# Sixteen expert tiles at fixed places, their weights by plain loads from the SP queue, in a hybrid diffusion step

## The chip, the cores and the metric

One NeuronCore of a Trainium2 chip runs one inference step, everything in float32. The metric is the device time of one execution in microseconds (us), lower is better.

## What is computed

640 tokens of width 1024 (128 context tokens and 512 latent tokens) go through one layer: a normed and modulated input projection, RWKV-7 scans in both directions, a spatially gated MLP and a convolution module, an output projection, and then a mixture of experts. The change is about the mixture of experts alone. Each token goes to 2 of 16 experts, so there are 1280 pairs of token and expert:

```python
gates = ...                                    # 2 of 16 experts for each token, softmax weights
gu = jnp.einsum('td,edf->tef', hb, lp['moe_w_gu'])      # 1024 -> 2 * 256, for each expert
g_, u_ = jnp.split(gu, 2, axis=-1)
act = jax.nn.silu(g_) * u_ * gb[..., None]
return jnp.einsum('tef,efd->td', act, lp['moe_w_down']) # 256 -> 1024
```

An expert's gate-and-up matrix is 2 MB and its down matrix 1 MB. Then y = x + gate * experts, and one final RMSNorm.

## The kernel before

The kernel is written engine by engine, and semaphores order it. After the scans (`scan_done`) each engine runs its `post_...` function. First, tile by tile over five tiles of 128 tokens, the output projection (`mix`), the second norm (`h2`), and the router's logits. `h_dram` gets the normed tokens, `sum_dram` the residual, to which experts' results are added later.

Then comes **the routing**, a long chain of small VectorE instructions (lines 1433 to 1571). It picks two experts for each token and gives each pair a slot. The slots are packed: expert e takes as many tiles of 128 slots as it needs, behind the tiles of expert e - 1. `ctile` is an expert's number of tiles, `cend` the running sum, `base` the first slot of an expert. Of these come three lists: `weight_u` (rows of the weights for each tile, VectorE's key "experts"), `token_u` (which token sits in which slot, key "tokens") and `sum_u` (key "sum_rows"). VectorE makes "experts" at line 1537, ahead of "tokens" at line 1564 and "sum_rows" at line 1571.

Semaphore waits count instructions: a wait for VectorE's key "experts" is a wait until VectorE has finished every instruction up to that one in its own order. GpSimd (POOL) waits for "experts" (line 1280) before its first fetch, and for "tokens" before the first fetch of rows.

Then come **the expert tiles**. For a tile i all of its inputs come by indirect DMA that GpSimd issues, into two buffers that take turns:

- `fetch_rows` (line 1269): 128 token rows of 4 KB, 0.5 MB
- `fetch_weights` (line 1255): gate-and-up matrix, 128 rows of 16 KB, 2 MB, into `wgu`; the buffer is free when TensorE has done "gu" of tile i - 2
- `fetch_down` (line 1262): 1 MB into `wdn`, free when "down" of tile i - 2 is done
- `add_rows` (line 1275): the tile's result, 0.5 MB, is added to rows of `sum_dram`; it waits for the add of the tile before

TensorE's order for tile i in the steady state is: `gate_up(i+1)` (line 1719), `turn_h(i+2)` (line 1708), `turn_act(i+1)` (line 1731), `down(i)` (line 1742). GpSimd's order is: rows of i + 2, gate-and-up of i + 2, down matrix of i + 1, add of i - 1.

Tiles 0 to 13 always run (`ALWAYS` is 14), 14 to 18 stand in an `If` each, on each engine, and the rest in one `If`. From the add of tile `ALWAYS - 1` on, GpSimd waits after each add until it has landed, and raises "tile_added". When all adds are in, SP loads `sum_dram` back (line 1212), ScalarE and VectorE make the final norm, and SP stores the output. `wgu` lies on the same memory as the output projection's weights (`wout`), and `wdn` in a place that is free once the scans are done. SP issues nothing between the load of `final_g` (line 1209) and line 1212.

Of the kernel before, what the change touches and what calls it, by code (L numbers as in the profile page):

```python
# [40 lines left out]
def build(nc, A, outs, counts):  # L41
# [25 lines left out]
    with ctx:  # L67
# [1025 lines left out]
        tokid = take(NT)  # L1093
        first_slot = take(CAP)
        prio16, prio4, step128, tile_no, part_no = take(NEXP), take(4), take(NT), take(CAP), take(1)
        b_router_bc = take(NEXP)
        wr_sb = take(KD * NEXP).rearrange("p (k e) -> p k e", k=KD)
        slot_no = take(P)
# [44 lines left out]


        GATHERS = [f"{n}_landed{s}" for n in ("gu", "down", "rows") for s in range(2)] + ["row_added"]
        ALWAYS, SINGLES = 14, 19

        def if_used(eng, used, i, run):
            before = dict(counts.total)
            with eng.If(used > i):  # L1150
                run()
            made = {n: v - before[n] for n, v in counts.total.items() if v != before.get(n, 0)}
            made = {n: by for n, by in made.items() if n not in GATHERS}
            if made:
                with eng.Else():
                    for n in made:
                        eng.wait_ge(counts.sem(n), before[n])
                    for n, by in made.items():
                        eng.sem_inc(counts.sem(n), by)  # L1159
# [23 lines left out]
        def post_loads(sp):  # L1183
            scan_done(sp)

            sp.wait_ge(*at("w_out_landed", "early"))
            sp.dma_start(wout[:, 5:8, :], A["w_out"][0].rearrange("(k p) n -> p k n", p=P)[:, 1:4, :]) \
                .then_inc(*up16("w_out_landed"))

            def spread(i):  # L1190

                for gi in range(2):
                    sp.dma_start(mods[:, i, gi, :], mod_dram[gi:gi + 1, i * D:(i + 1) * D].to_broadcast([P, D])) \
                        .then_inc(*up16("gate1_landed" if i == GATE1 else "mods_landed"))
            spread(GATE1)
            sp.dma_start(bc_row, A["norm2_g"].to_broadcast([P, D])).then_inc(*up16("vectors_landed"))
            sp.dma_start(wr_sb, A["w_router"].rearrange("(k p) e -> p k e", p=P)).then_inc(*up16("vectors_landed"))
            sp.dma_start(b_router_bc, A["b_router"].rearrange("(o e) -> o e", o=1).to_broadcast([P, NEXP])) \
                .then_inc(*up16("vectors_landed", "second norm"))
            for i in (SCALE2, SHIFT2, GATE2):  # L1200
                spread(i)
            for t in range(NT):
                sp.wait_ge(*at("dve_did", ("h2", t)))
                if t:
                    sp.wait_ge(*at("h2_stored", t - 1))
                sp.dma_start(sum_dram[t * P:(t + 1) * P, :], x1[:, t, :]).then_inc(*up16("sum_started"))
                sp.dma_start(h_dram[t * P:(t + 1) * P, :], h2[:, t % 2, :]).then_inc(*up16("h2_stored", t))
            sp.wait_ge(*at("dve_did", "scale2"))
            sp.dma_start(bc_row, A["final_g"].rearrange("(o e) -> o e", o=1).to_broadcast([P, D])).then_inc(*up16("vectors_landed"))
            sp.wait_ge(*at("tile_added"))  # L1210
            for t in range(NT):
                sp.dma_start(x1[:, t, :], sum_dram[t * P:(t + 1) * P, :]).then_inc(*up16(PICKS[t], t))  # L1212
            for t in range(NT):
                sp.wait_ge(*at("dve_did", ("out", t)))
                dst = outs[0][0] if t == 0 else outs[1][0, (t - 1) * P:t * P, :]
                sp.dma_start(dst, comb_rows[t]).then_inc(*up16("stored"))
# [7 lines left out]
        def post_pool(pool):  # L1224
# [12 lines left out]
            g.iota(prio16, pattern=[[-1, NEXP]], base=NEXP, channel_multiplier=0, allow_small_or_imprecise_dtypes=True) \  # L1237
                .then_inc(*up("pool_did"))
            g.iota(spare_row, pattern=[[0, 1]], base=-T, channel_multiplier=-1, allow_small_or_imprecise_dtypes=True) \
                .then_inc(*up("pool_did"))  # L1240
            g.iota(prio4, pattern=[[-1, 4]], base=4, channel_multiplier=0, allow_small_or_imprecise_dtypes=True) \
                .then_inc(*up("pool_did"))
# [40 lines left out]

            def fetches(first, end, call):
                if first == 0:
                    fetch_weights(0)
                    pool.wait_ge(*at("dve_did", "tokens"))
                    fetch_rows(0)
                    fetch_rows(1)
                    fetch_weights(1)  # L1290
                else:
                    for i in (first, first + 1):
                        call(i, fetch_rows)
                        call(i, fetch_weights)
                call(first, fetch_down)
                for i in range(first, end):
                    if i + 2 < end:
                        call(i + 2, fetch_rows)
                        call(i + 2, fetch_weights)
                    if i + 1 < end:  # L1300
                        call(i + 1, fetch_down)
                    if i > first:
                        if i == 1:
                            pool.wait_ge(*at("dve_did", "sum_rows"))
                            pool.wait_ge(*at("spare_filled"))
                            pool.wait_ge(*at("sum_started"))
                        call(i - 1, add_rows)
                call(end - 1, add_rows)
# [62 lines left out]
        def post_dve(dve):  # L1371
# [130 lines left out]
                after(("before", t))  # L1502
                v.tensor_tensor(nexp, nexp, tot[:, es], ALU.add).then_inc(*did(("prefix", t)))
            after(("prefix", NT - 1))
            s5 = steps5.rearrange("p (e j) -> p e j", e=NEXP)
            v.tensor_tensor(s5, bc(nexp, NT), step128.unsqueeze(1).to_broadcast([P, NEXP, NT]), ALU.is_gt).then_inc(*did("steps"))
            after("steps")
            v.tensor_reduce(ctile, s5, AX.X, ALU.add).then_inc(*did("expert_tiles"))
            after("expert_tiles")
# [1 line left out]
            after("expert_end")  # L1511
            v.tensor_tensor(base, cend, ctile, ALU.subtract).then_inc(*did("expert_start"))
            after("expert_start")
            v.tensor_scalar(base, base, float(P), None, ALU.mult).then_inc(*did("expert_base"))
            after("expert_base")
            v.tensor_tensor(by(prefix), by(prefix), base.unsqueeze(1).to_broadcast([P, NT, NEXP]), ALU.add).then_inc(*did("slot_all"))
            after("slot_all")
            for k, (pk, sl) in enumerate(((pick1, slots[:, 0:NT]), (pick2, slots[:, NT:2 * NT]))):
                after("picks")
# [5 lines left out]
                after(("slot_prod", k))  # L1525
                v.tensor_reduce(sl, by(prod), AX.X, ALU.add).then_inc(*did(("slot", k)))

            tc = tcmp.rearrange("p (i e) -> p i e", i=CAP)
            v.tensor_tensor(tc, bc(tile_no, NEXP), cend.unsqueeze(1).to_broadcast([P, CAP, NEXP]), ALU.is_ge).then_inc(*did("ended"))
            after("ended")  # L1530
            v.tensor_reduce(texp, tc, AX.X, ALU.add).then_inc(*did("tile_expert"))
            after("tile_expert")
            v.tensor_scalar(texp, texp, float(NEXP - 1), float(P), ALU.min, ALU.mult).then_inc(*did("expert_row"))
            after("expert_row")
            v.tensor_scalar(texp, texp, part_no, None, ALU.add).then_inc(*did("expert_rows"))
            after("expert_rows")
            v.tensor_copy(weight_u, texp).then_inc(*did("experts"))
            v.tensor_copy(used_i, cend[:, NEXP - 1:NEXP]).then_inc(*did("used"))

            after(("slot", 1))  # L1540
# [28 lines left out]
            v.tensor_tensor(spare, spare, ps[5][:, 0:CAP], ALU.add).then_inc(*did("sum_row"))  # L1569
            after("sum_row")  # L1570
            v.tensor_copy(sum_u, spare).then_inc(*did("sum_rows"))
            v.tensor_tensor(mods[:, GATE2, 1, :], mods[:, GATE2, 1, :], mods[:, GATE2, 0, :], ALU.subtract).then_inc(*did("slot_gate"))

            def gate_rows(i):
# [56 lines left out]
        def post_pe(pe):  # L1631
# [79 lines left out]
            def gate_up(i):  # L1711
                s = i % 2
                pe.wait_ge(*at("act_did", ("turn_h", i)))
                pe.wait_ge(*at("dve_did", ("turn_h", i)))
                pe.wait_ge(*at(f"gu_landed{s}", i))
                if i >= 2:
                    pe.wait_ge(*at("dve_did", ("gu", i - 2)))
                for c in range(KD):
                    x = T_.matmul(ps[2 + s][:, :], hT[:, s, c, :], wgu[:, s, c, :], start=(c == 0), stop=(c == KD - 1))  # L1719
                x.then_inc(*did(("gu", i)))  # L1720
# [13 lines left out]
            def down(i):  # L1734
                s = i % 2
                pe.wait_ge(*at("dve_did", ("turn_act", i)))
                pe.wait_ge(*at(f"down_landed{s}", i))
                if i:
                    pe.wait_ge(*at("dve_did", ("down", i - 1)))
                for hf in range(2):  # L1740
                    for c in range(2):
                        x = T_.matmul(ps[5 + hf][:, :], actT[:, s, c * P:(c + 1) * P], wdn[:, s, c, hf * 512:(hf + 1) * 512],  # L1742
                                      start=(c == 0), stop=(c == 1))
                x.then_inc(*did(("down", i)))
# [485 lines left out]
```

## Time and profile before

| | |
|---|---|
| time of the runs | 1003.32, 1003.51, 1006.74 us; median 1003.51 us |
| profiled execution, its own time | 1004.32 us |
| its span, from first to last instruction | 1002.6 us |
| TensorE (PE) busy | 797.8 us, 80% of the span |
| VectorE busy | 500.7 us, 50% |
| GpSimd busy | 141.4 us, 14% |
| mean granted clock of TensorE | 0.878 of full speed |

Busy shares are means over the span. The expert tiles run from about 743 to 980 us of the span.

### The profile page before, as it was taken

To read this page: it belongs to the slowest core of one execution; us is meant where nothing else is said; L and a number is where in the kernel's file an instruction comes from. 1 tells how busy PE (TensorE), PEld (TensorE's weight loads), DVE (VectorE), ACT (ScalarE), POOL (GpSimd) and SP (SyncE) were. 2 spreads that over 40 slices of the span, in tenths; PEclk is the share of its full clock that TensorE was granted. 3 is DMA by queue.
4 is the path that set the end of the run, shared out by engine and by line. 5 is a ranking of instruction groups with operands and counts; after the bars stand their busy time and mean duration, and the time that the engine had idled before them with its cause. 6 is when DMAs were issued, how large, how long until landed. Compare 5 with 4: busy or idle time off the path is not lost. (4 is left out here: it accounts for less than half of the span.)

```text
span 1002.6 us, 18024 instructions
## 1 busy us (share of the span) xinstructions
PE 797.8 (80%) x7510; PEld 497.2 (50%) x7510; DVE 500.7 (50%) x1054; ACT 263.9 (26%) x561; POOL 141.4 (14%) x136
## 2 busy tenths in 40 slices
PE   3579999999943627979699993999539999999940
PEld 3345455655532416767587871455424445444410
DVE  1220027576354898989989751342542333333322
ACT  2221013131236244556544630010100001000003
POOL 3000000000005030220210000000022433333220
PEclk9679999999976767979879895999659999999985
DMA  7951044063101000010000009511148999999855
GB/s 277 338 218 53 31 168 168 1 252 118 52 21 55 2 1 3 3 29 3 7 4 3 9 9 353 202 49 77 64 163 344 341 356 357 346 367 360 273 104 217
DMA packets 42329, 145.32 MB, mean 145 GB/s; under 512 B 5999, under 2 KB 8566, under 8 KB 37366
## 3 DMA queue, kind: packets, MB, share of 16 engines
q0 software_dynamic: 10368, 75.50, 21.9%
q1 hardware_dynamic: 31878, 68.63, 19.1%
q8 instruction: 62, 1.02, 0.4%
q14 instruction: 21, 0.17, 0.1%
HBM read 125.22 MB, written 19.43 MB: 144 GB/s over the span
## 5 line engine op out<-in xcount | busy, mean ns | idle before, releaser
L2172 PE MATMUL banks<-arena 128*128 128x512 f32 x304 | 157.4, 600 | 0.0
L1719 PE MATMUL banks<-arena 128*128 128x512 f32 x288 | 129.2, 602 | 1.1 <-ACT arena L1343 1.1
L2171 PEld LDWEIGHTS banks<-arena 128*128 128x128 f32 x304 | 57.9, 193 | 73.4 <-issue 71.5
L1719 PEld LDWEIGHTS banks<-arena 128*128 128x128 f32 x288 | 55.5, 193 | 71.1 <-issue 69.5
L1742 PE MATMUL banks<-arena 128*128 128x512 f32 x144 | 65.1, 595 | 1.6 <-DVEq L1159 1.6
L1591 DVE TENSOR_TENSOR arena<-arena,banks 128x256 f32<-128x256 f32 x18 | 7.6, 421 | 111.4 <-ACT arena L1349 105.6
L2051 DVE TENSOR_TENSOR arena<-arena 128x641 f32<-128x641 f32 x15 | 12.4, 827 | 99.6 <-ACT arena L1916 99.6
L2171 PE MATMUL banks<-arena 128*128 128x128 f32 x304 | 59.9, 279 | 1.5 <-ACT arena L201 1.5
L1349 ACT ACTIVATE arena<-banks 128x256 f32<-128x256 f32 x18 | 6.9, 384 | 180.6 <-PE banks L1719 180.6
L775 DVE TENSOR_TENSOR arena<-arena 128x30 f32<-128x30 f32 (+14 forms) x120 | 52.3, 436 | 4.1
L2041 DVE SCALAR_TENSOR_TENSOR arena<-arena 128x640 f32<-128x640 f32 x60 | 49.7, 877 | 0.0
L772 DVE TENSOR_TENSOR arena<-arena 128x30 f32<-128x30 f32 (+14 forms) x120 | 45.7, 381 | 2.7
L2172 PEld LDWEIGHTS banks<-arena 128*128 128x128 f32 x304 | 46.7, 194 | 0.0
L541 POOL MEMSET arena<- 128x2560 f32 x1 | 2.2, 2231 | 290.8 <-ACT catBC L211 290.8
L1606 DVE SCALAR_TENSOR_TENSOR arena<-banks,loraT,arena 128x512 f32<-128x512 f32 x36 | 25.4, 746 | 32.7 <-PE banks L1742 32.7
L1742 PEld LDWEIGHTS banks<-arena 128*128 128x128 f32 x144 | 26.1, 191 | 28.6 <-issue 26.0
L1255 POOL DMA_INDIRECT arena<-in_moe_w_gu_dram,loraT x18 | 17.2, 954 | 162.7 <-DVE arena L1551 115.1
L1652 PE MATMUL banks<-arena,catBC 128*128 128x512 f32 x80 | 36.0, 603 | 0.3 <-DVE rkvT L1398 0.3
L1652 PE MATMUL banks<-arena,rkvT 128*128 128x512 f32 x80 | 35.3, 593 | 0.0
L2155 PE MATMUL banks<-arena 128*128 128x512 f32 x80 | 34.5, 592 | 0.0
L1913 ACT ACTIVATE arena<-banks 128x128 f32<-128x128 f32 x15 | 4.2, 278 | 105.5 <-PE banks L2172 105.5
L1275 POOL DMA_INDIRECT sum_rows<-arena,loraT x18 | 29.0, 1609 | 20.7 <-DVE arena L1606 7.8
(349 smaller groups left out, 1492.9 us busy)
## 6 DMA issues: line engine op xcount, KB each, us to landing
arena<-in_ada_w_dram SPq DMA_DIRECT2D x12, 2048.0 KB, 12.5
arena<-in_w_in_dram SPq DMA_DIRECT2D x5, 2048.0 KB, 15.1
arena<-modulations SPq DMA_DIRECT2D x8, 512.0 KB, 8.2
sum_rows<-arena SPq DMA_DIRECT2D x5, 512.0 KB, 2.7
h_rows<-arena SPq DMA_DIRECT2D x5, 512.0 KB, 3.6
arena<-sum_rows SPq DMA_DIRECT2D x5, 512.0 KB, 5.9
out_dram<-arena SPq DMA_DIRECT2D x5, 512.0 KB, 2.7
arena<-in_x_sample_dram SPq DMA_DIRECT2D x4, 512.0 KB, 11.2
```

The costliest lines, as they stand in the source:

```text
L772: v.tensor_tensor(t, vsub[:, j + 1:32, j:j + 1].to_broadcast([P, n, j]), vsub[:, j:j + 1, 0:j].to_broadcast([P, n, j]), ALU.mult).then_inc ...
L775: v.tensor_tensor(vsub[:, j + 1:32, 0:j], vsub[:, j + 1:32, 0:j], t, ALU.add).then_inc(*up("inverse_step", ("sub_add", m, j)))
L1255: g.indirect_dma_start(wgu[:, s, :, :].rearrange("p k n -> p (k n)"), None, wgu_rows, bass.IndirectOffsetOnAxis(ap=weight_u[:, i:i + 1], a ...
L1275: g.indirect_dma_start(sum_dram, bass.IndirectOffsetOnAxis(ap=sum_u[:, i:i + 1], axis=0), yrow[:, i % 2, :], None, compute_op=ALU.add).the ...
L1606: v.scalar_tensor_tensor(yrow[:, i % 2, cs], ps[5 + hf][:, :], slot_gate[:, i:i + 1], gate_row[:, i % 2, cs], ALU.mult, ALU.mult) \
L1652: x = T_.matmul(ps[6 + hf][:, :], lhs, wout[:, i, hf * 512:(hf + 1) * 512], start=(i == 0), stop=(i == KD - 1))
L1719: x = T_.matmul(ps[2 + s][:, :], hT[:, s, c, :], wgu[:, s, c, :], start=(c == 0), stop=(c == KD - 1))
L1742: x = T_.matmul(ps[5 + hf][:, :], actT[:, s, c * P:(c + 1) * P], wdn[:, s, c, hf * 512:(hf + 1) * 512], start=(c == 0), stop=(c == 1))
L2041: v.scalar_tensor_tensor(dst, src, ccol[:, 2 * k + c:2 * k + c + 1], dst, ALU.mult, ALU.add) \
L2155: x = T_.matmul(ps[2 + t % 2][:, :], h1T[:, k, t * P:(t + 1) * P], wslot(n)[:, k, :], start=(k == 0), stop=(k == KD - 1))
L2171: T_.matmul(ctx_[:, 0:P], w, h1T[:, k, 0:P], start=(k == 0), stop=(k == KD - 1))
L2172: x = T_.matmul(lat[:, :], w, h1T[:, k, P:T], start=(k == 0), stop=(k == KD - 1))
```

## The change

With the routing's new slots, tile e for e from 0 to 15 is always expert e's first 128 tokens. What an expert has above 128 tokens goes into tiles behind the sixteenth. So the weights of the first sixteen tiles are known before the routing. SP loads them with plain DMAs (line numbers of the kernel after are left out): the down matrices 0 and 1 ahead of the stores of `h2`, the gate-and-up matrices 0 and 1 behind the load of `final_g`, and the rest in the order gate-and-up i, down i. GpSimd fetches weights from tile 16 on only. `ALWAYS` is 16 (`NEXP`). VectorE's five instructions that make `weight_u` move behind "sum_rows", and the slot arithmetic changes. GpSimd's wait for "experts" ahead of its first fetch stays where it was.

```diff
-        ALWAYS, SINGLES = 14, 19
+        ALWAYS, SINGLES = NEXP, 19
...
+            def load_down(i):
+                if i >= 2:
+                    sp.wait_ge(*at("pe_did", ("down", i - 2)))
+                sp.dma_start(wdn[:, i % 2, :, :].rearrange("p k n -> p (k n)"), A["moe_w_down"][0, i].rearrange("(p k) n -> p (k n)", k=2)) \
+                    .then_inc(*up16(f"ring_landed{2 + i % 2}", ("down", i)))
+
+            def load_gate_up(i):
+                sp.wait_ge(*at("pe_did", ("gu", i - 2) if i >= 2 else ("mix", NT - 1)))
+                sp.dma_start(wgu[:, i % 2, :, :].rearrange("p k n -> p (k n)"), A["moe_w_gu"][0, i].rearrange("(p k) n -> p (k n)", k=KD)) \
+                    .then_inc(*up16(f"ring_landed{i % 2}", ("gu", i)))
+            for i in range(2):
+                load_down(i)
             for t in range(NT):
                 sp.wait_ge(*at("dve_did", ("h2", t)))
...
             sp.dma_start(bc_row, A["final_g"].rearrange("(o e) -> o e", o=1).to_broadcast([P, D])).then_inc(*up16("vectors_landed"))
+            for i in range(2):
+                load_gate_up(i)
+            for i in range(2, ALWAYS):
+                load_gate_up(i)
+                load_down(i)
             sp.wait_ge(*at("tile_added"))
...
                 if first == 0:
-                    fetch_weights(0)
                     pool.wait_ge(*at("dve_did", "tokens"))
                     fetch_rows(0)
                     fetch_rows(1)
-                    fetch_weights(1)
                 else:
                     for i in (first, first + 1):
                         call(i, fetch_rows)
                         call(i, fetch_weights)
-                call(first, fetch_down)
+                    call(first, fetch_down)
                 for i in range(first, end):
                     if i + 2 < end:
                         call(i + 2, fetch_rows)
-                        call(i + 2, fetch_weights)
-                    if i + 1 < end:
+                        if i + 2 >= ALWAYS:
+                            call(i + 2, fetch_weights)
+                    if ALWAYS <= i + 1 < end:
                         call(i + 1, fetch_down)
...
-            s5 = steps5.rearrange("p (e j) -> p e j", e=NEXP)
-            v.tensor_tensor(s5, bc(nexp, NT), step128.unsqueeze(1).to_broadcast([P, NEXP, NT]), ALU.is_gt).then_inc(*did("steps"))
+            s5 = steps5[:, 0:NEXP * (NT - 1)].rearrange("p (e j) -> p e j", e=NEXP)
+            v.tensor_tensor(s5, bc(nexp, NT - 1), step128[:, 1:NT].unsqueeze(1).to_broadcast([P, NEXP, NT - 1]), ALU.is_gt).then_inc(*did("steps"))
...
-            v.tensor_scalar(base, base, float(P), None, ALU.mult).then_inc(*did("expert_base"))
+            v.scalar_tensor_tensor(base, base, float(P), more_base, ALU.mult, ALU.add).then_inc(*did("expert_base"))
+            v.tensor_scalar(cend, cend, float(NEXP), None, ALU.add).then_inc(*did("expert_base"))
+            v.tensor_scalar(sel, prefix, float(P), None, ALU.is_ge).then_inc(*did("expert_base"))
+            v.tensor_tensor(by(prefix), by(prefix), first_base.unsqueeze(1).to_broadcast([P, NT, NEXP]), ALU.add).then_inc(*did("first_slot"))
             after("expert_base")
-            v.tensor_tensor(by(prefix), by(prefix), base.unsqueeze(1).to_broadcast([P, NT, NEXP]), ALU.add).then_inc(*did("slot_all"))
+            v.tensor_tensor(by(sel), by(sel), base.unsqueeze(1).to_broadcast([P, NT, NEXP]), ALU.mult).then_inc(*did("more_slot"))
+            after("more_slot")
+            after("first_slot")
+            v.tensor_tensor(prefix, prefix, sel, ALU.add).then_inc(*did("slot_all"))
...
-            tc = tcmp.rearrange("p (i e) -> p i e", i=CAP)
-            v.tensor_tensor(tc, bc(tile_no, NEXP), cend.unsqueeze(1).to_broadcast([P, CAP, NEXP]), ALU.is_ge).then_inc(*did("ended"))
-            after("ended")
-            v.tensor_reduce(texp, tc, AX.X, ALU.add).then_inc(*did("tile_expert"))
-            after("tile_expert")
-            v.tensor_scalar(texp, texp, float(NEXP - 1), float(P), ALU.min, ALU.mult).then_inc(*did("expert_row"))
-            after("expert_row")
-            v.tensor_scalar(texp, texp, part_no, None, ALU.add).then_inc(*did("expert_rows"))
-            after("expert_rows")
-            v.tensor_copy(weight_u, texp).then_inc(*did("experts"))
...
             v.tensor_copy(sum_u, spare).then_inc(*did("sum_rows"))
+            tc = tcmp.rearrange("p (i e) -> p i e", i=CAP)
+            v.tensor_tensor(tc, bc(tile_no, NEXP), cend.unsqueeze(1).to_broadcast([P, CAP, NEXP]), ALU.is_ge).then_inc(*did("ended"))
+            after("ended")
+            v.tensor_reduce(texp, tc, AX.X, ALU.add).then_inc(*did("tile_expert"))
+            after("tile_expert")
+            v.tensor_scalar(texp, texp, float(NEXP - 1), float(P), ALU.min, ALU.mult).then_inc(*did("expert_row"))
+            after("expert_row")
+            v.tensor_scalar(texp, texp, part_no, None, ALU.add).then_inc(*did("expert_rows"))
+            after("expert_rows")
+            v.tensor_copy(weight_u, texp).then_inc(*did("experts"))
...
-                pe.wait_ge(*at(f"gu_landed{s}", i))
+                pe.wait_ge(*(at(f"gu_landed{s}", i) if i >= ALWAYS else at(f"ring_landed{s}", ("gu", i))))
...
-                pe.wait_ge(*at(f"down_landed{s}", i))
+                pe.wait_ge(*(at(f"down_landed{s}", i) if i >= ALWAYS else at(f"ring_landed{2 + s}", ("down", i))))
```

Two more iotas (`first_base`, `more_base`) make constants for the new slots on GpSimd.

## Rows read from the trace of the kernel before

**Rows 1.** Windows: stretch, busy us (and count) of each engine, clock, DMA share, GB/s.

```profile
786.00:850.00 64.00, 63.80 (x183) 31.11 (x182) 21.14 (x32) 4.85 (x10) 25.61 (x23) 1.00 1.02 362
```

**Rows 2.** Timeline of TensorE, steady state: start us, us, what.

```profile
781.87 3.60 PE L1742 MATMUL banks<-arena 128*128 128x512 f32 x8
785.30 7.03 PE L1719 MATMUL banks<-arena 128*128 128x512 f32 x16
...
793.61 3.60 PE L1742 MATMUL banks<-arena 128*128 128x512 f32 x8
797.04 7.03 PE L1719 MATMUL banks<-arena 128*128 128x512 f32 x16
```

**Rows 3.** Timeline of GpSimd, same tile; in brackets the idle time before and its releaser.

```profile
785.74 0.94 POOL L1262 DMA_INDIRECT arena<-in_moe_w_down_dram,loraT  x1 [3.92 <-PE banks L1742]
787.20 1.61 POOL L1275 DMA_INDIRECT sum_rows<-arena,loraT  x1 [0.51 <-DVE arena L1606]
789.11 0.99 POOL L1269 DMA_INDIRECT arena<-h_rows,loraT  x1 [0.30 <-issue]
792.61 0.95 POOL L1255 DMA_INDIRECT arena<-in_moe_w_gu_dram,loraT  x1 [2.52 <-PE banks L1719]
```

**Rows 4.** DMA view, 786 to 850 us: queue's share; issues with us to landing.

```profile
q0 software_dynamic: 3084, 23.14, 101.9%
...
arena<-in_moe_w_gu_dram,loraT POOLq DMA_INDIRECT x5, 9.9
```

**Rows 5.** Timeline of VectorE in the routing.

```profile
730.72 0.24 DVE L1516 TENSOR_TENSOR arena<-arena 128x80 f32<-128x80 f32 x1
731.00 0.24 DVE L1524 TENSOR_TENSOR arena<-arena 128x80 f32<-128x80 f32 x1
...
732.04 0.56 DVE L1529 TENSOR_TENSOR arena<-loraT,arena 128x400 f32<-128x400 f32 x1
...
733.74 0.18 DVE L1537 CAST loraT<-arena 128x25 uint32<-128x25 f32 x1
...
742.83 0.18 DVE L1564 CAST loraT<-banks 128x25 uint32<-128x25 f32 x1 [4.64 <-PE banks L1696]
...
743.60 0.18 DVE L1571 CAST loraT<-arena 128x25 uint32<-128x25 f32 x1
```

**Rows 6.** Timeline of GpSimd and of TensorE at the first tile.

```profile
743.29 0.95 POOL L1269 DMA_INDIRECT arena<-h_rows,loraT  x1 [6.40 <-DVE loraT L1566]
...
747.62 1.97 PE L1708 MATMUL banks<-ident,arena 128*128 128x128 f32 x8 [4.83 <-DMA arena<-h_rows,loraT]
750.43 9.61 PE L1719 MATMUL banks<-arena 128*128 128x512 f32 x16 [0.83 <-ACT arena L1343]
```

**Rows 7.** DMA view, 2 MB issued at 241.38 us; both issued 241 to 242 us (median).

```profile
arena<-in_ada_w_dram SPq DMA_DIRECT2D x1, 2048.0 KB, 8.0
...
arena<-in_ada_w_dram SPq DMA_DIRECT2D x2, 2048.0 KB, 10.4
```

**Rows 8.** Windows, a stretch with only plain loads running; columns as in rows 1.

```profile
50.00:60.00 10.00, 4.00 (x12) 2.83 (x13) 5.02 (x24) 5.69 (x15) 0.00 (x0) 0.50 1.05 387
```

**Rows 9.** Timeline of TensorE, tiles 15 and 16.

```profile
926.23 7.03 PE L1719 MATMUL banks<-arena 128*128 128x512 f32 x16
...
938.20 7.03 PE L1719 MATMUL banks<-arena 128*128 128x512 f32 x16
```

**Rows 10.** Timelines at the end: GpSimd's adds of tiles 15 to 17, VectorE.

```profile
957.64 1.58 POOL L1275 DMA_INDIRECT sum_rows<-arena,loraT  x1 [0.30 <-issue]
965.79 1.58 POOL L1275 DMA_INDIRECT sum_rows<-arena,loraT  x1 [6.57 <-DVE arena L1578]
973.13 1.56 POOL L1275 DMA_INDIRECT sum_rows<-arena,loraT  x1 [5.76 <-issue]
...
950.33 1.41 DVE L1606 SCALAR_TENSOR_TENSOR arena<-banks,loraT,arena 128x512 f32<-128x512 f32 x2 [1.96 <-PE banks L1742]
...
962.25 1.41 DVE L1606 SCALAR_TENSOR_TENSOR arena<-banks,loraT,arena 128x512 f32<-128x512 f32 x2 [1.98 <-PE banks L1742]
```

More of the change, by code:

```diff
@@ L1095, in build @@
         prio16, prio4, step128, tile_no, part_no = take(NEXP), take(4), take(NT), take(CAP), take(1)
+        first_base, more_base = take(NEXP), take(NEXP)
         b_router_bc = take(NEXP)
@@ L1151, in if_used @@
                 run()
-            made = {n: v - before[n] for n, v in counts.total.items() if v != before.get(n, 0)}
+            made = {n: v - before.get(n, 0) for n, v in counts.total.items() if v != before.get(n, 0)}
             made = {n: by for n, by in made.items() if n not in GATHERS}
@@ L1239, in post_pool @@
             g.iota(spare_row, pattern=[[0, 1]], base=-T, channel_multiplier=-1, allow_small_or_imprecise_dtypes=True) \
+                .then_inc(*up("pool_did"))
+            g.iota(first_base, pattern=[[P, NEXP]], base=0, channel_multiplier=0, allow_small_or_imprecise_dtypes=True) \
+                .then_inc(*up("pool_did"))
+            g.iota(more_base, pattern=[[-P, NEXP]], base=(NEXP - 1) * P, channel_multiplier=0, allow_small_or_imprecise_dtypes=True) \
                 .then_inc(*up("pool_did"))
```

## Prediction

> **What bounds the kernel now.** I read the windows first, then TensorE's and GpSimd's timelines of one tile, then the DMA view, then the timelines of the routing and of the end.
>
> In the expert tiles TensorE is busy 63.8 us of 64, at the full granted clock [rows 1]. It starts a gate-and-up block every 797.04 - 785.30 = 11.74 us [rows 2], so it waits for nothing that matters, and weights that come sooner can't shorten a tile. But the DMA engines have a busy share of 1.02 there [rows 1, 4]. A tile moves 3.15 MB of weights, 0.52 MB of token rows and 0.52 MB of results, 4.19 MB in 11.74 us, or 357 GB/s. Where only plain loads run, the same engines move 387 GB/s [rows 8]. So DMA has no more than some 5 to 8% to spare behind a bound TensorE. It holds because each load is issued as soon as its buffer is free, far ahead of its use. The gather of a gate-and-up matrix is issued when "gu" of tile i - 2 is done and takes 9.9 us to land [rows 4]. The one issued at 792.61 is for the second block from there, at 797.04 + 11.74 = 808.78 [rows 2, 3], 16.2 us later. That leaves 6 us.
>
> Before the tiles, the first tile waits for its token rows, not for weights: GpSimd fetches them at 743.29, once the "tokens" are there, and TensorE starts at 747.62, released by that gather [rows 6]. Its weights had been asked for while VectorE was still in the routing, behind "experts".
>
> At the end the adds follow each other: 957.64, 965.79, 973.13 [rows 10].
>
> **The routing.** Removed ahead of "tokens": five VectorE instructions, from 732.04 to 733.83, the start of the cast behind 733.74 [rows 5], so 1.8 us. Added: beside `base` a longer instruction instead of a short one, and four more on 16 or 80 elements, two of them independent of their neighbours. A dependent step on 80 elements takes 0.28 us (L1516 to L1524 [rows 5]), an independent one about half. I take 2 x 0.28 behind `base` in place of one, and 0.1 for each of the independent ones: + 0.6 us. So "tokens" come 1.2 us sooner (between 0.9 and 1.4). One might stop here.
>
> But GpSimd still waits for "experts" ahead of its first fetch, and "experts" is now behind "sum_rows". Before, it was there 9 us ahead of "tokens"; now it is the last. "sum_rows" starts at 743.60 now [rows 5], and 1.2 us sooner with the change: 742.4. The first of the five may start 0.1 behind it, they take 1.9 us to the end of the last, and GpSimd needs 0.28 (the lag from the end of "tokens", 743.01, to 743.29 [rows 5, 6]): 744.6 to 744.7, against 743.29. So the first tile starts **1.3 us later** (1.0 to 1.6). All else follows it.
>
> The two pairs of matrices that land during the routing save nothing, since the first tile didn't wait for them. If weights had been late, they would be worth up to a load's 8 us. The down matrices 0 and 1 stand ahead of the stores of `h2` on SP's queue, and two issues of about 0.5 us and 2.1 MB (5.4 us of the engines) lie in a stretch where the DMA is nearly idle; I cost them at nothing. Were the first store late, the token tiles' `h2` buffers would hold up TensorE by at most those 5.4 us.
>
> **The order on SP's queue.** This is the term that decides. SP issues gate-and-up i, down i, gate-and-up i + 1, each behind a wait. Down i waits for "down" of tile i - 2. On TensorE "gu" of i - 1 is done ahead of "down" of i - 2 (two transposes and the down block lie between, 4.9 us: from 785.30 + 7.03 = 792.33 to 793.61 + 3.60 = 797.21 [rows 2]). So gate-and-up i + 1, whose buffer is free, stands behind the wait of down i, and is issued 5 us later than GpSimd issues it now. Both go out together, the 1 MB first, when "down" of i - 2 is done. In times of [rows 2, 3]: TensorE's down block ends at 785.47, the issuer reacts 0.27 us later, 785.74, and TensorE wants the 2 MB at 797.04. **It has 11.3 us for 3.15 MB.**
>
> How long do they take? Two plain loads of 2 MB issued within half a us take 8.0 and, since the median of the pair is 10.4, 12.8 us [rows 7]; the second adds 12.8 + 0.5 - 8.0 = 5.3. So 1 MB and then 2 MB land 8.0 + 5.3 / 2 = 10.7 us after the first issue, if nothing else runs: within the 11.3 by 0.6. But GpSimd's add and its gather of rows are issued 1.5 and 3.4 us after the down fetch [rows 3], in the midst of it, and they use the same engines. Of a tile's 11.74 us of a fully busy DMA the weights take 3.15 / 0.387 = 8.1 us and the rows 0.52 / 0.387 = 1.35; the add, which reads and writes, is left with 2.3. No row of before shows two queues at once. Below, the weights are not delayed at all (10.7); above, both transfers come ahead of them (10.7 + 2.3 + 1.35 = 14.4). I take the add in full and the rows not, 13.0, since the add's eight pieces for each engine fit between the weights' remaining eight or so, and the rows come after them. **A stall is then 13.0 - 11.3 = 1.7 us.**
>
> The Trainium skill bears on this step ("DMA: Bandwidth & Descriptors", "Queues, rings and completion order"): each engine takes turns between the queues that have work, a packet at a time. [...]
>
> A stall comes at every second tile, not each: where "gu" k was 1.7 us late, "down" of k - 2 had been done before it, so the next pair was issued on time and has 1.7 us more. The matrices 3 to 15 come this way; 3, 5, ..., 15 stall: 7 x 1.7 = **11.9 us** (0 to 7 x 3.1 = 21.7).
>
> **The passage to tile 16.** GpSimd issues the 2 MB gather for tile 16 when "gu" of 14 is done, 6.9 us behind the down block [rows 2]. Its data flow after 0.95 of issue and about 2 us (the first rows' gather needs 4.3 in all, less 0.95 and 1.35 [rows 6]), so 10 us after matrix 15's issue; then some 2 us of matrix 15 are left and share half and half. **+ 2.0 us** (0 to 3).
>
> **The end.** With `ALWAYS` 16, tiles 14 and 15 shed their branches: tile 15 to 16 takes 938.20 - 926.23 = 11.97 us [rows 9] against 11.74, so **- 0.2** (two fewer such tiles lie partly where others remain). GpSimd no longer waits for add 14 to land before it issues down 17 and add 15. Add 15 could go at 951.74 + 0.25, when VectorE is done, and goes at 957.64 [rows 10]; this is what delays the chain. Then add 16 goes behind VectorE at 963.66 + 0.25 = 963.9 and not at 965.79, and add 17 follows it by the same 7.34. **- 1.9 us** (0 to -2.5).
>
> 18 tiles run in both: I worked the routing out from the reference's inputs; the experts get 21 to 175 pairs, and two have more than 128. An empty expert would have cost a 19th tile, 11.7 us.
>
> **The sum**: + 1.3 + 11.9 + 2.0 - 0.2 - 1.9 = + 13.1, so 1004.3 + 13.1 = 1017.4 in the profiled execution's own time. That is 0.8 above the median of the runs, so 1016.5 for the median.
>
> **The rivals.**
>
> - *Hidden.* The weights are hardly delayed by GpSimd's transfers. Then stalls and passage are 0, and + 1.3 - 0.2 - 1.9 = - 0.8: 1002.7. For it: the 0.6 us to spare, and pieces of 16 KB where rows 7 have 2 KB. Against: a DMA share of 1.02 now. It decides from a delay of under 0.6 us; delays of up to 1.4 us leave the whole within 0.5%. Beside it the Trainium skill says, in the same page's "Issuing engine by pattern", that loads by SP are generally faster than by GpSimd; the trace has 8.0 us for a plain 2 MB alone.
> - *DMA first come.* GpSimd's add and rows both come ahead of the 2 MB: + 21.7 + 2.0 - 0.8 = + 22.9, so 1026.
> - *Faster.* No stall, and the wait for "experts" costs nothing: - 1.2 - 0.2 - 2.5 = - 3.9 at most, 999.6. Beyond 0.5% it would need a DMA that frees TensorE, which hardly waits now.
> - *It doesn't do what it says.* The early weights save nothing at the start; I hold this for nearly certain, and it is in the sum.
>
> **Chances.** Stalls with a total of + 5 to + 18: 0.50, with a range of its own from 1009 to 1021. Both ahead: 0.14. Hidden or nearly: 0.32. Faster: 0.04. 0.5% is 5 us, about what a measurement can tell from no change. So slower 0.64, same 0.32, faster 0.04. The range reaches from the hidden case to the upper bound, 1002 to 1025.
>
> **What would show it.** GpSimd's first gather at about 744.6, its releaser line "experts". TensorE at L1719's successor waiting for DMA in odd tiles, 1 to 2 us each; gate-and-up blocks 11.74 and 13.4 us apart in turn; SP's issues in pairs, down and gate-and-up, just behind TensorE's down block. Add 16 0.25 us behind VectorE. The prediction is wrong if blocks stay 11.74 us apart, or if the stalls stand at even tiles too.

## The result and the profile after

The kernel after takes 1011.0 us in the median of 21 runs (1004.2 to 1018.9), the kernel before 1005.8 us (21 runs on the same chip, 1001.1 to 1011.5). The ratio is 1.0053, 95% interval 1.0032 to 1.0074: slower by 5.3 us (3.2 to 7.4). Forecast was + 13.1. So the forecast had the direction right and the size wrong. The profiled execution is with 1018.9 us the slowest of the 21; its span is 1017.1 us.

**The start.** VectorE and GpSimd at the first tile (start us, us, what, and in brackets the idle time before and its releaser), to be held against [rows 5, 6]:

```profile
742.84 0.18 DVE L1582 CAST loraT<-banks 128x25 uint32<-128x25 f32 x1 [4.64 <-PE banks L1724]
...
745.39 0.18 DVE L1599 CAST loraT<-arena 128x25 uint32<-128x25 f32 x1
...
747.22 1.15 POOL L1292 DMA_INDIRECT arena<-h_rows,loraT  x1 [125.07 <-DVE arena L1600]
...
754.51 10.03 PE L1747 MATMUL banks<-arena 128*128 128x512 f32 x16 [0.83 <-ACT arena L1365]
```

"tokens" is made at 742.84 and "experts" at 745.39 (end 745.57), but GpSimd's first gather starts only at 747.22, that is 1.65 us behind the end of "experts" and not 0.28. In between GpSimd loads the tile count (0.49 us, from 745.61) and passes its other waits. The first gate-and-up block starts at 754.51 instead of 750.43. The stretch ahead of the routing, which the change doesn't touch, came out 1.3 us longer in this execution (the last router matmuls start at 715.13 and at 713.81); so counted from there, the first block starts 39.38 - 36.62 = 2.8 us later.

**The tiles.** TensorE at the largest stall, and SP's issues for it:

```profile
834.07 3.60 PE L1770 MATMUL banks<-arena 128*128 128x512 f32 x8
841.43 8.80 PE L1747 MATMUL banks<-arena 128*128 128x512 f32 x16 [3.76 <-DMA arena<-in_moe_w_gu_dram]
```

```profile
825.96 0.33 SPq L1207 DMA_DIRECT2D arena<-in_moe_w_down_dram  x1
826.33 0.56 SPq L1212 DMA_DIRECT2D arena<-in_moe_w_gu_dram  x1
```

This is what the prediction described: both loads go out together, just behind the down block that ended ahead of 825.96, and TensorE, which wanted the 2 MB at about 837.7, starts at 841.43. The list of DMA issues (how many, KB each, median us to landing):

```profile
arena<-in_moe_w_gu_dram SPq DMA_DIRECT2D x16, 2048.0 KB, 11.6
```

The 16 loads of 2 MB land 8.8 to 14.9 us after their issue, with the deadline near 11. That is why the stalls are so uneven. At each odd tile from 3 to 15 the block starts 0.24 or 0.25 us after its 2 MB has landed, so there the load is what TensorE waits for. From the first issue of the pair it is 12.9 us on average to the landing of the 2 MB at these tiles, where the prediction took 13.0. The intervals between the eighteen gate-and-up blocks, in order, are 11.74, 11.82, 11.93, 11.81, 12.14, 11.81, 15.67, 13.51, 12.10, 11.81, 13.00, 11.81, 13.44, 11.82, 14.79, 13.51, 11.81 (starts of the L1747 groups, subtracted; the n-th one ends with the start of tile n's block). The third, fifth, seventh and so on, up to the fifteenth, are the long ones, as forecast, but they run from 0.2 to 3.9 us over 11.74 and not to 1.7 each. After the two large stalls the next interval, 13.51, is long too. The window over that block shows why (columns as in [rows 1]):

```profile
841.40:850.10 8.70, 8.67 (x17) 3.77 (x18) 0.00 (x0) 0.00 (x0) 2.56 (x2) 0.80 1.02 339
```

The granted clock is 0.80 of full speed there: after 3.76 us of idling, part of the block ran at the lower level, and the block took 8.80 us instead of 7.03. First to last block take 214.5 us, 199.7 before. In all TensorE waits 9.7 us ahead of gate-and-up blocks, and the blocks themselves take 3.9 us more than at 7.03 each.

**The end.** The last adds, and SP's load of the sum, against [rows 10]:

```profile
970.92 1.59 POOL L1298 DMA_INDIRECT sum_rows<-arena,loraT  x1 [0.48 <-DVE arena L1634]
982.85 1.58 POOL L1298 DMA_INDIRECT sum_rows<-arena,loraT  x1 [10.34 <-DVEq L1160]
990.17 1.56 POOL L1298 DMA_INDIRECT sum_rows<-arena,loraT  x1 [5.75 <-issue]
...
997.51 2.37 SPq L1231 DMA_DIRECT2D arena<-sum_rows  x5
```

From the last gate-and-up block (969.03) to the last add 21.1 us, 23.0 before: 1.9 less, as forecast. From there to SP's load it is 7.34 us (997.51 - 990.17), 6.75 before. Then something that wasn't forecast: from SP's load to the end of the span 19.6 us, 22.7 before. Most of it is one instruction with which GpSimd ends the program, a DRAIN. Duration in ns (least, median, most), here and before:

```profile
L67 POOLq DRAIN  x1: 3335/3335/3335, 1013.5 to 1013.5; - x1
```

```profile
L67 POOLq DRAIN  x1: 5948/5948/5948, 996.4 to 996.4; - x1
```

It starts 0.17 us after the last store has landed, and takes 2.6 us less than before. What its duration goes by is shown at the end.

### The profile page after: what moved, and what is told of

Same layout as the page of the kernel before. It is cut to its first block and busy times, and to the rows that moved or that the text cites. A ratio compares the mean times of both kernels' runs of the same rounds, so it can differ in the third digit from the quotient of the medians.

```text
span 1017.1 us, 17975 instructions
## 1 busy us (share of the span) xinstructions
PE 808.3 (79%) x7510; PEld 502.3 (49%) x7510; DVE 501.6 (49%) x1058; ACT 263.8 (26%) x561; POOL 111.6 (11%) x106
## 5 line engine op out<-in xcount | busy, mean ns | idle before, releaser
L1747 PE MATMUL banks<-arena 128*128 128x512 f32 x288 | 133.5, 619 | 10.9 <-DMA arena<-in_moe_w_gu_dram 8.2
L1747 PEld LDWEIGHTS banks<-arena 128*128 128x128 f32 x288 | 56.3, 198 | 85.6 <-issue 83.9
L1292 POOL DMA_INDIRECT arena<-h_rows,loraT x18 | 17.7, 983 | 144.8 <-DVE arena L1600 125.1
```

Of the source, the lines that this page charges most:

```text
L1292: g.indirect_dma_start(hrow[:, s, :], None, h_dram, bass.IndirectOffsetOnAxis(ap=token_u[:, i:i + 1], axis=0)).then_inc(*up16(f"rows_lande ...
```

## The experiments

Ratios are to the kernel before, run beside it on the same chip. "Start" is from the last router matmuls to the first gate-and-up block, "tiles" from the first to the last such block, "adds" from there to the last add, "end" from SP's load of the sum to the span's end, all from one profile each, worked out like the figures above. The 7 us or so from the last add to SP's load (6.7 to 8.2) are in none of the four.

| kernel | median us | ratio (95% interval) | start | tiles | adds | end |
|---|---|---|---|---|---|---|
| before | 1005.8 | | 36.6 | 199.7 | 23.0 | 22.7 |
| after | 1011.0 | 1.0053 (1.0032 to 1.0074) | 39.4 | 214.5 | 21.1 | 19.6 |
| after, again | 1013.1 | 1.0069 (1.0042 to 1.0096) | 39.5 | 213.6 | 21.1 | 19.6 |
| SP's order | 1003.0 | 0.9965 (0.9939 to 0.9991) | 39.5 | 199.5 | 21.1 | 19.9 |
| GpSimd's wait | 1008.5 | 1.0015 (0.9989 to 1.0040) | 35.5 | 211.7 | 21.0 | 19.6 |
| both | 994.2 | 0.9900 (0.9855 to 0.9945) | 35.6 | 198.4 | 21.2 | 19.6 |
| both, again | 999.9 | 0.9931 (0.9906 to 0.9955) | 35.6 | 199.4 | 21.1 | 19.7 |
| before with ALWAYS 16 | 999.7 | 0.9944 (0.9923 to 0.9965) | 36.7 | 199.5 | 21.2 | 22.2 |
| adds left out | 1002.1 | 0.9975 (0.9948 to 1.0002) | 39.4 | 201.3 | 21.1 | 18.5 |
| wait behind GpSimd's own work | 1015.7 | 1.0114 (1.0071 to 1.0157) | 38.8 | 210.9 | 21.1 | 19.9 |
| loads 0 and 1 later | 1002.7 | 0.9977 (0.9957 to 0.9997) | 40.2 | 199.1 | 21.0 | 20.0 |
| plain loads from GpSimd | 1005.7 | 0.9991 (0.9962 to 1.0020) | 39.5 | 199.8 | 21.3 | 22.0 |
| 2 MB ahead of 1 MB | 1002.3 | 0.9973 (0.9947 to 1.0000) | 39.5 | 203.6 | 21.0 | 20.2 |

**SP's order mended.**

```diff
+            load_gate_up(2)
             for i in range(2, ALWAYS):
-                load_gate_up(i)
+                if i + 1 < ALWAYS:
+                    load_gate_up(i + 1)
                 load_down(i)
```

> The kernel after with one edit: SP loads gate-and-up matrix i + 1 ahead of down matrix i, so that no gate-and-up load stands behind the wait for a down block. Theory order: the stalls ahead of gate-and-up blocks of odd tiles come from the late, paired issue. They go (no wait for a load of over 0.3 us from tile 3 to 15), the time falls by 4 to 8 us against the kernel after, to about 0.1% above the kernel before. Rival contention: two queues at once slow the loads so much that the stalls stay even with 5 us more lead; the time stays within 2 us of the kernel after.

The stalls are gone: 199.5 us for the tiles, intervals of 11.73 to 11.81. The gain is a little larger than expected, 0.9% of the time between the two ratios, and the kernel comes out 0.35% (0.09 to 0.61) below the kernel before, not 0.1% above it. TensorE and SP:

```profile
798.13 1.06 PE L1738 MATMUL banks<-ident,arena 128*128 128x128 f32 x8
```

```profile
791.46 0.33 SPq L1207 DMA_DIRECT2D arena<-in_moe_w_down_dram  x1
798.32 0.33 SPq L1212 DMA_DIRECT2D arena<-in_moe_w_gu_dram  x1
803.19 0.33 SPq L1207 DMA_DIRECT2D arena<-in_moe_w_down_dram  x1
```

SP issues the 2 MB at 798.32, right behind the gate-and-up block that frees the buffer (the next group on TensorE starts at 798.13), and no longer together with the down matrix 4.9 us later.

**GpSimd's wait for "experts" moved to tile 1**, ahead of its first add; and **both edits together**, twice.

```diff
-            pool.wait_ge(*at("dve_did", "experts"))
             for n in (("pe_did", ("mix", NT - 1)), ("pe_did", ("turn_h2", NT - 1)), ("h2_stored", NT - 1)):
...
                             pool.wait_ge(*at("dve_did", "sum_rows"))
+                            pool.wait_ge(*at("dve_did", "experts"))
```

> The kernel after with GpSimd's wait for experts moved from ahead of its first fetch to tile 1 (beside its wait for sum_rows); SP's order as in the kernel after. Theory wait: the wait itself and what GpSimd does behind it (other waits, loading the tile count) stand on the path to the first tile's rows. The first gather starts at or before 0.3 us behind the end of the VectorE instruction that makes tokens, so 4.0 to 4.5 us sooner than in the kernel after; the time falls by 4 us against it and the stalls in the tiles stay. Rival: the rows only land later for the DMA traffic of SP's loads; then the first tile starts less than 1 us sooner.

> Both edits together. If order and wait are separate causes, the gains add: 8 to 12 us below the kernel after, and 3 to 4 us (0.3 to 0.4%) below the kernel before: 1.3 us from the shorter VectorE chain and 1.9 us from the adds at the end. If either cause was only standing in for the other (a later start gives the loads more lead), the sum falls short by over 2 us.

> The version with both edits once more, for a narrower interval: 7 to 12 us below the kernel before, no block later than 11.8 us. The stretch ahead of the expert tiles, which no edit touches, differed by 7 us between profiles; if that goes with the execution and not with the program, the last router matmul starts at another time than the 710.4 us of the first profile of this same kernel.

With the wait moved, the start takes 35.5 us, 3.9 less than in the kernel after, the stalls stay (tiles 211.7 us), and the time falls by 0.4%, as expected. VectorE's "tokens" and GpSimd in the version with both:

```profile
738.12 0.18 DVE L1584 CAST loraT<-banks 128x25 uint32<-128x25 f32 x1 [4.64 <-PE banks L1726]
...
738.60 1.15 POOL L1294 DMA_INDIRECT arena<-h_rows,loraT  x1 [121.18 <-DVE loraT L1586]
```

The first gather starts 0.3 us behind the end of "tokens". Both edits together are 1.5% and 1.2% below the kernel after, against 0.9 and 0.4 for each alone: they add. Against the kernel before it is 1.0% and 0.7% faster, the best version tried, and more than the 0.3 to 0.4% first expected: the end of the span gives some 3 us that weren't in the sum. In the second profile of this same kernel the last router matmuls start at 720.92 and in the first at 710.42 (first the first profile, then the second):

```profile
710.42 3.57 PE L1717 MATMUL banks<-loraT,rkvT 128*128 128x16 f32 x16 [0.83 <-ACT rkvT L1359]
```

```profile
720.92 3.56 PE L1717 MATMUL banks<-loraT,rkvT 128*128 128x16 f32 x16 [0.83 <-ACT rkvT L1359]
```

So the stretch ahead of the tiles goes by the execution and not by the program, and comparisons of whole spans between single profiles mislead here; the table compares stretches.

**The kernel before with ALWAYS 16.**

> The kernel before with ALWAYS 16 instead of 14 and nothing else. Theory end: GpSimd's wait for the landing of add 14 delays the chain of the last adds; without it add 16 starts 1.9 us sooner relative to the last gate-and-up block, and the time falls by 1.5 to 2.5 us (0.2%). Rival: the last adds are held by something else, the interval from the last gate-and-up block to the last add stays 23.0 us, and the time is that of the kernel before.

The stretch of the adds falls from 23.0 to 21.2 us and the tiles by 0.2. The time fell by 0.56% (0.35 to 0.77), more than the 1.5 to 2.5 us expected, and the four stretches together make 2.4 us, 0.24%. The rest is in none of them and stays open. This run also sets the measure for the other versions, which all have `ALWAYS` 16: its interval (0.9923 to 0.9965) overlaps with those of the version with both edits (0.9855 to 0.9945 and 0.9906 to 0.9955). By the profiles' stretches that version gains 3 us over this one, 1.1 at the start and 2.6 at the end less 0.5 between the last add and SP's load. The timed runs do not show clear of noise that moving the loads to SP brings anything beyond `ALWAYS` 16.

**Adds of tiles 1 to 13 left out**, in the kernel after; the sum misses their results.

```diff
                 pool.wait_ge(*at("dve_did", ("down", i)))
+                if 0 < i < ALWAYS - 2:
+                    return
                 if i:
-                    pool.wait_ge(*at("row_added", i - 1))
+                    pool.wait_ge(*at("row_added", i - 1 if i > ALWAYS - 2 else 0))
...
-                if i >= 2:
+                if i >= 2 and not 0 < i - 2 < ALWAYS - 2:
                     dve.wait_ge(*at("row_added", i - 2))
```

The waits for those adds go with them; they couldn't be met.

> The kernel after without the adds of tiles 1 to 13 (their results never reach the sum; all else, the row gathers too, stays). Theory contention: the paired 1 MB and 2 MB loads alone land within the time TensorE leaves them, and GpSimd's add is what makes them late. Without it the stalls ahead of gate-and-up blocks fall to under 0.3 us each, at most 3 us in all, and the time falls by 3 to 8 us against the kernel after. Rival lead: the lead of 11.3 us is too short by itself; at least half of the stalled time stays.

The tiles take 1.8 us more than with the order mended, where the kernel after takes 15; nearly all of it is one interval of 13.39, ahead of tile 11:

```profile
883.98 7.11 PE L1749 MATMUL banks<-arena 128*128 128x512 f32 x16 [1.49 <-DVE arena L1636]
```

The trace puts the idle time down to VectorE, but tile 11's 2 MB, issued at 871.16, landed 12.6 us later at 883.74, 0.24 us ahead of the block; so it was a late load here too, with no add beside it, and longer than the 0.3 us that the expectation allowed. The median of the 2 MB loads of tiles 3 to 15 is 10.7 us from the pair's first issue to landing, as in the prediction's sum without GpSimd's transfers. The time falls by 0.8% against the kernel after. So the late paired issue does nearly all of its harm together with the adds. (Without the adds GpSimd also issues its row gathers sooner, 1.7 us behind the load of the down matrix instead of 3.6; the effect of that wasn't tried apart.)

**The 2 MB ahead of the 1 MB, both as late as in the kernel after.**

```diff
+            load_gate_up(2)
             for i in range(2, ALWAYS):
-                load_gate_up(i)
+                sp.wait_ge(*at("pe_did", ("down", i - 2)))
+                if i + 1 < ALWAYS:
+                    load_gate_up(i + 1)
                 load_down(i)
```

> The kernel after with SP still waiting for down block i - 2 ahead of both loads, but issuing gate-and-up i + 1 first and down i second. The 2 MB load starts as late as in the kernel after but has no 1 MB ahead of it on its queue. By my sum it lands 8.0 + 2.3 = 10.3 us after its issue, 1 us within the 11.3: stalls under 2 us in all, time within 2 us of the version with the order mended. Rival: the late issue alone makes the stalls, whatever stands ahead; then over 6 us of stalls stay.

The median is within 1 us of the version with the order mended. In the profile, of the slowest execution of this kernel, every interval is 11.73 to 11.81 but one of 15.95, in which TensorE waits 2.61 us for token rows and its small transposes behind that wait are slower. No gate-and-up block waits for its weights: from tile 3 to 15 they land 8.2 to 10.9 us after the first issue, 0.7 us or more ahead of the block. So it is the 1 MB ahead on the same queue, with the add beside it, that makes the 2 MB late.

**Plain loads from GpSimd**, in the order of the kernel before, for tiles 2 to 15.

```diff
+                if i < ALWAYS:
+                    pool.wait_ge(*at("pe_did", ("gu", i - 2)))
+                    g.dma_start(wgu[:, s, :, :].rearrange("p k n -> p (k n)"), A["moe_w_gu"][0, i].rearrange("(p k) n -> p (k n)", k=KD)) \
+                        .then_inc(*up16(f"gu_landed{s}", i))
+                    return
...
```

The down matrices are loaded likewise, SP's loop for tiles 2 to 15 goes, and TensorE waits for GpSimd's loads.

> The kernel after, but the weights of tiles 2 to 15 come by plain loads that GpSimd issues, in the order of the kernel before; SP loads only tiles 0 and 1. Theory: order and second queue make the stalls, not plain loads as such. Gate-and-up blocks stay 11.74 us apart. The part from SP's first load of the sum to the end of the span was 22.2 to 22.7 us in the two kernels in which GpSimd issues 72 DMAs and 19.6 to 19.9 us in four in which it issues 40; if it goes by GpSimd's DMAs, it is over 22 us here (68 DMAs), if it goes by SP's plain loads of weights or by the indirect form, under 20.5.

No stalls, so plain loads as such are harmless. And the end takes 22.0 us (21.96), near the kernels with 72 DMAs from GpSimd. The bound set was "over 22", so it was missed by a hair, but the value is some 2 us from the kernels with 40. With the adds left out, 27 DMAs, it is 18.5.

**GpSimd's wait behind its own work.** The wait for "experts" takes the place of the wait for "tokens", behind the load of the tile count.

> The kernel after with GpSimd's wait for experts moved behind its other waits and its load of the tile count, but still ahead of the first gather (it takes the place of the wait for tokens). Theory: of the 4 us by which the first gather was late, about 1.4 us are GpSimd's own work behind the wait and the rest is the wait. The first gather starts 0.3 us behind the cast that makes experts, 1.3 us sooner than in the kernel after relative to the end of the slot matmuls. Rival: GpSimd is held by something else, such as VectorE's 1.2 us instruction on 1024 elements that runs then; the first gather stays 1.6 us behind experts.

```profile
746.11 0.18 DVE L1598 CAST loraT<-arena 128x25 uint32<-128x25 f32 x1
...
746.58 1.85 POOL L1292 DMA_INDIRECT arena<-h_rows,loraT  x1 [123.81 <-DVE loraT L1598]
```

The first gather starts at 746.58, 0.29 us behind the end of this cast; from the end of the slot matmuls it is 3.1 us, 4.4 in the kernel after. So 1.4 us of the late start are what GpSimd does behind its wait. The rows landed later, though, so that the first block gained only 0.6. The four runs were slower than the kernel after all the same, but the intervals overlap (1.0071 to 1.0157, and 1.0042 to 1.0096 for the kernel after beside it), and this says nothing about the edit. The profile shows something else: with the same order on SP's queue as in the kernel after, TensorE waits here at even tiles (0.9 us at tile 4, 1.3 at 6, 3.8 at 8, 1.0 at 14), and hardly at odd ones.

**Loads for tiles 0 and 1 only when VectorE has the tile count**, beside both edits.

> The kernel with both edits, but with the loads for tiles 0 and 1 held back until VectorE has the tile count (some 9 us ahead of tokens), so none lands earlier in the routing. If the early loads save nothing, the first tile starts as soon as in the version with both edits, to 0.3 us, and the time is the same within 1.5 us. Rival: two pairs already landed free the DMA engines for the rows; then the first tile's rows land over 1 us later here.

The expectation failed and the rival held. The gather of the first rows, issued at 740.9, and the same gather in the version with both edits:

```profile
arena<-h_rows,loraT POOLq DMA_INDIRECT x1, 9.2
```

```profile
arena<-h_rows,loraT POOLq DMA_INDIRECT x1, 4.5
```

Beside 6 MB on SP's queue a gather of 0.5 MB lands in 9.2 us instead of 4.5, and the first tile starts 4.6 us later (40.2 against 35.6).

**The kernel after once more.**

> The kernel after once more, for a second profile. If the stalls at odd tiles are set by loads that land within a few tenths of a us of the deadline, their sum differs from execution to execution: other than the 14.6 us of the first profile, between 3 and 15 us, and always at odd tiles. If they were set by the order alone they would be the same in both.

The excess in the tiles is about 14 us again (213.6 us of tiles, with intervals up to 15.72), 8.9 us of it waiting for weights. The waits have other sizes, and one stands at an even tile, 1.18 us at tile 14, so "always at odd tiles" was wrong. Tile 8 has a long interval too, 14.70, but no wait: the block of tile 7, behind a wait of 3.82 us, took 9.99 us instead of 7.03. This profiled execution was the slowest of its eleven, too.

## Why the prediction was wrong

The direction and the mechanism held, and the size did not: + 13.1 forecast, + 5.3 measured. The step that failed is the price of the order on SP's queue, 11.9 + 2.0 = 13.9 us in the sum; the timed runs give about 9 (8 to 12) in its place. And one term stood at nothing that is worth - 2.6 us, GpSimd's DRAIN at the end. Step by step:

- **The order on SP's queue** was the mechanism. That the loads go out together, 4.9 us late, that mostly every second tile stalls, that it takes the adds to make it so: order, missing adds and swapped loads show each of these. The term was mis-sized. In the timed runs the order is worth 1.0053 against 0.9965, 0.9% or about 9 us; with the wait moved in both, 1.0015 against 0.9900 and 0.9931, it is 0.8 to 1.2%. In the first two profiles the tiles take 14 to 15 us more than with the order mended, but that this is near 13.9 is luck: only 9.7 and 8.9 us of it are the waits that were forecast, and 3.9 and 3.5 us are slower blocks, most of that behind long waits (1.8 us, once 3.0), which I hadn't counted. The landing times themselves were well sized: 10.7 us without the adds, and 12.9 with them on average at the odd tiles of the first profile. But I made of the 13.0 a stall of 1.7 us at each of seven tiles, where landings spread from 8.8 to 14.9 around the deadline, so that waits at odd tiles run from 0.1 to 3.8 us. Both profiles are of the slowest executions; a third with the same order, with only the wait moved, is not, and has 211.7 us of tiles, 12 over. Whether recording a profile itself lengthens the stalls wasn't tried.
- **The passage to tile 16** (+ 2.0) isn't borne out as a term of its own. No block waits for tile 16's matrix. It was to come on top of the 1.7 at tile 15, 3.7 in all; the intervals ahead of tile 15 are 3.1 and 0.9 us over 11.74 in the two profiles of the kernel after.
- **"Odd tiles alone"** was too strict. I had named stalls at even tiles as a sign of being wrong, and there is one in the second profile; with the wait behind GpSimd's own work nearly all are at even tiles. The part that held is that a stall gives the next pair more time.
- **The start** was + 1.3 forecast and + 2.8 measured. That the late "experts" would hold up the first gather was right. What failed here is "GpSimd needs 0.28": behind that wait GpSimd still has its other waits and the load of the tile count to do, 1.65 us in all. The trace of before had it: "experts" is done at 733.92 [rows 5], and GpSimd's first fetch came 1.8 us later, hidden then. The shorter VectorE chain was right: 1.3 us, forecast 1.2.
- **The early loads save nothing** was true against the kernel before, where nothing but the rows was late at the first tile. But the reason was too broad: plain loads from SP that still run at the time of the first gather cost 4.6 us, so it matters that they are early.
- **The end** held to the tenth in its stretches: - 1.9 for the adds, - 0.2 for the branches. Missing was the stretch behind SP's last loads, - 3.1 us, of which - 2.6 are the DRAIN, and + 0.6 between the last add and these loads.
- The sum with measured terms: + 2.8 + 9 - 1.9 - 0.2 + 0.6 - 3.1 = + 7.2, at the upper end of the interval of 3.2 to 7.4. `ALWAYS` 16 alone gave 3 us more than its stretches, which no term here has.
- The rivals: "hidden" fell, as did "both ahead". The measured time lies between the hidden case and the forecast one, which I had as two separate cases where one spread of landing times covers both.

## What to carry to other kernels

On a queue with blocking waits, write the loads in the order in which their buffers come free, not in the order of tiles; one transposed pair cost 5 us of lead at every tile. Where a landing time is near its deadline, forecast a spread of stalls rather than one stall. When an instruction moves, look for everyone who waits for its count, and count what the waiting engine still does behind the wait. And run the small parts of a change alone: here `ALWAYS` 16 by itself made the kernel before 0.56% faster, and the whole change with both edits 0.7 and 1.0%.

## What the runs showed that I had not expected

- The duration of GpSimd's DRAIN at the end goes with the number of DMAs that GpSimd has issued: 5.95 us with 72, 5.62 with 68, 3.34 with 40, 2.27 with 27, the same to the ns in all profiles with the same number. That is 0.082 us for each DMA and 0.07 besides. In the thirteen profiles the stretch from SP's last loads to the end of the span is 22.0 to 22.7 us with 68 or 72, 19.6 to 20.2 us with 40, 18.5 us with 27. It doesn't matter whether the DMAs are plain or indirect: the 68 hold 28 plain ones. So each load that GpSimd no longer issues saves 0.082 us at the end of this kernel.
- The stretch ahead of the router's end lasts 710 to 721 us for the same program. Between 300 and 600 us the granted clock was 0.84 in the short one and 0.79 in the long one.
